# Second layer of the compression in pieces, slabs asked for early, state copies in pieces

## The chip, the cores and the metric

The kernel runs on one core of a Trainium2 chip. Times are device microseconds (us) of one execution. The core has a matmul engine (TensorE, in traces PE; its weight loads are PEld), VectorE (DVE), ScalarE (ACT), GpSimd (POOL) and a queue engine, SyncE (SP), which here only issues DMAs. Each engine works through its own program in order and waits on semaphores.

## What is computed

One step of a two-layer model for 256 prompt tokens and 8 sequences of 8 new tokens, 320 tokens of 1024 features in all, in float32. Layer 0: half a feed-forward block, a convolution module, half a feed-forward block. Then shared keys and values are made, and layer 1 attends to them. The part around the change, cut from the reference:

```python
def conv_module(h, prev, w_pw1, w_dw, b_dw, ln_g, ln_b, w_pw2):
    a, b = jnp.split(h @ w_pw1, 2, axis=-1)
    v = a * jax.nn.sigmoid(b)
    full = jnp.concatenate([prev, v], axis=1)
    c = depthwise_conv(full, w_dw) + b_dw            # 31 taps
    n = layernorm(c) * ln_g + ln_b
    return jax.nn.silu(n) @ w_pw2, full[:, -(CONV_W - 1):]

def compress(rows, w1, b1, w2, b2, pe):              # keys and values of 2048 cached tokens
    ch = rows.reshape(B, n16, 16, N_KV, HEAD_DIM)    # per sequence, 16 pages of a cache
    z = first[:, :-1] + second[:, 1:] + (b1 + pe * w1)
    return jax.nn.gelu(z) @ w2 + b2                  # @ w2: the second layer
```

The window state of each sequence (512 rows of 512 numbers) is also handed on, moved up by 8 rows, and the convolution's state likewise.

## The kernel before

**Matmuls in three parts.** A float32 product is made of three float32r products (lines 587 to 589) of a high and a low part: ScalarE copies the raw slab W[:, u] to its high part (`split`, L1081), VectorE subtracts to get the low part (`low`, L1423). Weights come in slabs of 1024 KB into W[:, 0] and W[:, 1] in turn; SP asks for a slab when the low part of its forerunner is made (`slabs`, L394), with a first pair that can have waits of its own (`first`).

**The convolution's stage.** `pw1` (8 slabs) gives the gated rows. Behind it TensorE starts on the compression while VectorE runs the 31 taps; then VectorE, ScalarE and two mean matmuls (`channel_mean`, L657) normalise the rows, SiLU follows, and `pw2` (4 slabs) reads them.

**The compression's loop.** For each of the 8 sequences, 8 tiles j. SP (for sequence 0 GpSimd) gathers 16 pages in two halves (`cached_halves`, `load_half`, L370), reading the page numbers from a table first (L364). Half 0 holds tiles 0 to 3, half 1 tiles 4 to 7; a half of the next sequence is asked for when GpSimd has read the last tile of the old one. Per tile ScalarE copies the high part (`cached_high`, L1159), GpSimd subtracts the low part (`cached_low`, L521), and TensorE runs 12 products of 512 columns (`cached_first`); four buffers of tiles go round. After the eighth tile ScalarE applies GELU for keys and for values (`cached_gelu`, L1172) into hgel, which lies in W[:, 1]. TensorE runs the second layer of sequence b - 1 behind tile 2 of sequence b (`cached_second`): two matmuls for keys (L700), then four times a bias matmul (L704) and a value matmul (L705). ScalarE brings the results out behind tile 5 (`cached_results`, L1177 and L1179).

**What sets the order.** pw2's slab 0 is asked for when the raw weights of the compression in W are used up; then SP stores the convolution's rows and runs all gathers; then it waits until the last sequence has passed the second layer (`kv_ready`, 2 * NB) and asks for slab 1. GpSimd stores the window state of all sequences by one DMA (L529) and the convolution's state by one (L532) when its last tile is done. After the loop ScalarE makes mean, squares, root, table loads and SiLU in that order; the first rows of pw2 wait for them.

**Around pw1's end.** ScalarE copies tiles 0 to 2 of sequence 0 and splits the first half of the compression weights (`w1_high`, L1209) between its work on the last two slabs of pw1; VectorE makes the low part (L1623) ahead of its work on the last slab (L1500, L1502, L1615, L1617).

## Time and profile before

| | |
|---|---|
| median of three runs | 1666.93 us (1665.25 to 1667.81) |
| the profiled execution | 1666.83 us, its span 1665.2 us |
| busy share of the span | TensorE 95%, VectorE 61%, ScalarE 37%, GpSimd 16% |
| mean granted TensorE clock | 0.958 |
| pw1's end, start of the compression | 304 to 309 us |
| sequences 1 to 7 of the compression | 349 to 544 us |
| pw2 | 552 to 604 us |
| 128 KB gather of the compressed cache, issue to landing | 2.3 us (median) |

A row of a timeline gives start, duration, engine, line, operation, the tiles written and read, the shape, and in brackets how long the engine stood idle before and what ended that. A granted clock of 1.00 is 2.4 GHz, 0.50 is 1.2 GHz.

### The profile page before, as it was taken

How to read it: one execution, taken by the hardware profiler on the slowest of the kernel's cores; microseconds unless marked ns; L12 is line 12 of the kernel's file. 1: busy time of each engine (PE TensorE's matmuls, PEld its weight loads, DVE VectorE, ACT ScalarE, POOL GpSimd, SP SyncE). 2: the span in 40 equal slices, each digit the busy share in tenths (PEclk: the TensorE clock that was granted, in tenths of full speed). 3: DMA queues.
4: the chain of work that ended last, by engine and by line, in shares of the span. 5: the costliest groups of instructions: out<-in, count | busy, mean ns of one | idle time of the engine just before them, and what ended most of it. 6: DMA issues, size and time to landing. Idle time of an engine off the chain costs nothing.

```text
span 1665.2 us, 29697 instructions
## 1 busy us (share of the span) xinstructions
PE 1587.5 (95%) x10651; PEld 1471.2 (88%) x10651; DVE 1007.7 (61%) x1899; ACT 619.6 (37%) x867; POOL 259.4 (16%) x286
## 2 busy tenths in 40 slices
PE   8999999899999499999999999999988888999997
PEld 7999999777777499999999999999755658999997
DVE  6666455699921476665554666544875655766654
ACT  5333334333333343333334333333653443433322
POOL 0000004367675000000001000000324440000000
PEclk9999999899999699999999999999799999999999
DMA  5445456255553534444485444445318873344343
GB/s 191 151 151 189 142 169 236 86 166 153 158 153 114 242 123 161 145 146 136 154 244 172 148 150 143 139 163 164 125 54 265 274 245 128 138 145 148 130 152 101
DMA packets 93280, 266.19 MB, mean 160 GB/s; under 512 B 12376, under 2 KB 61913, under 8 KB 77943
## 3 DMA queue, kind: packets, MB, share of 16 engines
q1 hardware_dynamic: 85655, 233.14, 41.8%
q0 software_dynamic: 7216, 27.73, 4.8%
q10 hardware_dynamic: 320, 4.19, 1.1%
q8 instruction: 49, 0.80, 0.2%
q14 instruction: 40, 0.33, 0.1%
HBM read 261.35 MB, written 12.64 MB: 165 GB/s over the span
## 4 chain that ended last, share of the span: by engine, by line
PE 88%; DMA 3%; DVE 2%; issue 2%; ACT 1%; SPq 1%; POOLq 1%; POOL 0%; DVEq 0%; ACTq 0%
PE PSA L587 26%; PE PSA L588 26%; PE PSA L589 26%; DMA W<-in_w_pw 2%; PE PSA L948 2%; PE PSA L856 1%; PE PSA L896 1%; DMA G_f<-in_cache_kv 1%; PE PSA L916 1%; PE PSA L865 1%; PE PSA L883 1%; PE PSA L705 1%; PE PSA L704 1%; POOLq L355 1%; PE PSA L736 0%
## 5 line engine op out<-in xcount | busy, mean ns | idle before, releaser
L587 PE MATMUL PSA<-H_f32r,S_f32r 128*128 128x320 f32 (+1 forms) x1888 | 603.1, 319 | 33.5 <-DVE S_f32r L1423 18.8
L588 PE MATMUL PSA<-H_f32r,S_f32r 128*128 128x320 f32 (+1 forms) x1952 | 624.3, 320 | 0.0
L589 PE MATMUL PSA<-H_f32r,S_f32r 128*128 128x320 f32 (+1 forms) x1888 | 598.8, 317 | 0.0
L1423 DVE TENSOR_TENSOR S_f32r<-W,S_f32r 128x2048 fp32r<-128x2048 f32 (+1 forms) x177 | 362.7, 2049 | 129.4 <-ACT S_f32r L1081 121.9
L1081 ACT ACTIVATE S_f32r<-W 128x2048 fp32r<-128x2048 f32 (+1 forms) x177 | 303.3, 1714 | 275.1 <-PE PSA L589 251.6
L587 PEld LDWEIGHTS PSA<-H_f32r,S_f32r 128*128 128x128 f32 x1888 | 362.9, 192 | 40.1 <-DVE S_f32r L1423 18.4
L588 PEld LDWEIGHTS PSA<-H_f32r,S_f32r 128*128 128x128 f32 x1952 | 374.8, 192 | 6.7
L589 PEld LDWEIGHTS PSA<-H_f32r,S_f32r 128*128 128x128 f32 x1888 | 362.5, 192 | 3.8
L588 PE MATMUL PSA<-G_f32r,S_f32r 128*128 128x320 f32 (+1 forms) x832 | 270.0, 324 | 0.0
L587 PE MATMUL PSA<-G_f32r,S_f32r 128*128 128x320 f32 x704 | 218.0, 310 | 0.0
L589 PE MATMUL PSA<-G_f32r,S_f32r 128*128 128x320 f32 x704 | 217.5, 309 | 0.0
L1116 ACT ACTIVATE tmp<-tmp 128x320 f32<-128x320 f32 x96 | 45.3, 472 | 439.1 <-DVE tmp L1500 439.1
L588 PEld LDWEIGHTS PSA<-G_f32r,S_f32r 128*128 128x128 f32 x832 | 157.6, 189 | 5.9
L1500 DVE TENSOR_TENSOR tmp<-PSA,stat 128x320 f32<-128x320 f32 x96 | 47.2, 491 | 179.4 <-PE PSA L589 178.5
L1650 DVE SCALAR_TENSOR_TENSOR PSA<-G_f,vec_table,PSA 128x64 f32<-128x64 f32 x480 | 140.1, 383 | 0.0
L587 PEld LDWEIGHTS PSA<-G_f32r,S_f32r 128*128 128x128 f32 x704 | 132.2, 188 | 0.0
L589 PEld LDWEIGHTS PSA<-G_f32r,S_f32r 128*128 128x128 f32 x704 | 132.2, 188 | 0.0
L587 PE MATMUL PSA<-rows_f32r,S_f32r 128*128 128x512 f32 x192 | 78.9, 411 | 7.8 <-DVE G_f L1617 4.9
L521 POOL TENSOR_TENSOR G_f32r<-G_f,rows_f32r 128x1024 fp32r<-128x1024 f32 x32 | 75.8, 2383 | 17.4 <-ACT rows_f32r L1159 17.4
L589 PE MATMUL PSA<-rows_f32r,S_f32r 128*128 128x512 f32 x192 | 77.5, 404 | 0.0
L1159 ACT ACTIVATE rows_f32r<-G_f 128x1024 fp32r<-128x1024 f32 x48 | 50.7, 1058 | 52.8 <-PE PSA L589 37.9
L359 POOL DMA_DIRECT2D G_f<-in_cache_kv x96 | 51.7, 539 | 83.9 <-PE PSA L948 48.7
(256 smaller groups left out, 1449.5 us busy)
## 6 DMA issues: line engine op xcount, KB each, us to landing
W<-in_w_up SPq DMA_DIRECT2D x87, 1024.0 KB, 4.8
W<-in_w_down SPq DMA_DIRECT2D x64, 704.0 KB, 4.1
G_f<-in_cache_cmp SPq DMA_DIRECT2D x224, 128.0 KB, 2.3
W<-in_w_pw SPq DMA_DIRECT2D x12, 1024.0 KB, 5.6
G_f<-in_cache_kv POOLq DMA_DIRECT2D x96, 128.0 KB, 4.4
G_f<-in_cache_keys SPq DMA_DIRECT2D x64, 128.0 KB, 3.3
W<-in_win_cache SPq DMA_DIRECT2D x16, 512.0 KB, 7.8
S_f<-in_cache_keys SPq DMA_DIRECT2D x64, 128.0 KB, 2.6
```

The source lines that it names most:

```text
L359: eng.dma_start(page[:, 4 * g + k, :], src).then_inc(loaded, 16)
L521: t = pool.tensor_tensor(lo[:, :, 0:NKV * P].rearrange("p c (n x) -> p c n x", x=32), STG[j // 4][:, :, j % 4, :, :].rearrange("p n c x -> ...
L587: pe.matmul(out, w[0], x[0], start=start, stop=False)
L588: pe.matmul(out, w[0], x[1], start=False, stop=False)
L589: return pe.matmul(out, w[1], x[0], start=False, stop=stop)
L948: mm = pe.matmul(PS[7][q * HD:q * HD + HD, branch * P:branch * P + P], PT[0:n, c * P + q * HD:c * P + q * HD + HD], v[:, q * P:q * P + P], ...
L1081: act.activation(flat_slab[u][HI][:, 0:ph.cols], flat_slab[u][RAW][:, 0:ph.cols], ACT.Copy) \
L1116: act.activation(tmp[:, u, :], tmp[:, u, :], func).then_inc(m["act_glu"], 1)
L1159: a = act.activation(hi[:, :, 0:NKV * P].rearrange("p c (n x) -> p c n x", x=32), STG[u][:, :, j % 4, :, :].rearrange("p n c x -> p c n x" ...
L1423: dve.tensor_tensor(lo, raw, hi, ALU.subtract).then_inc(m["lo_ready"], 1)
L1500: dve.tensor_tensor(tmp[:, u, :], PS[2 * u + gate][:, 0:T], stat[:, 2, :], ALU.mult) \
L1650: dve.scalar_tensor_tensor(o, x, w, o, ALU.mult, ALU.add).then_inc(m["conv_step"], 1)
```

## The change

hgel moves from W[:, 1] to tmp. So pw2's slab 1 needs no wait for the second layer, and SP asks for it right behind slab 0, ahead of the gathers. The second layer is cut: keys behind tile 1, two value groups behind tile 2, two behind tile 3; the bias matmuls go, and GpSimd adds the bias to all values of all sequences by one operation in the kv stage. The results come out behind tile 7. The window state is stored sequence by sequence, each behind that sequence's last tile on GpSimd. The norm's mean, centring, squares, second mean and root move ahead into the last two sequences; the last second layer uses another bank. Tiles 0 to 2 of sequence 0 are copied ahead of pw1's last pair of slabs.

```diff
-        hgel = area(W[:, 1, :], 0, 2, 512)
+        hgel = tmp[:, :, :].rearrange("p a t -> p (a t)")[:, 0:1024].rearrange("p (c n) -> p c n", c=2)
...
                 if first:
                     for u in range(2):
-                        if u and between:
-                            between()
                         for sem_, n in first[u]:
                             sp.wait_ge(sem_, n)
                         load(0, u)
+                if behind_first:
+                    behind_first()
...
-            for g in range(NKV):
-                sp.dma_start(b2v[0:1, g * HD:g * HD + HD], ins["b_cmp2"][1:2, :]).then_inc(m["misc_loaded"], 16)
+            sp.dma_start(b2v[:, :], ins["value_bias"]).then_inc(m["misc_loaded"], 16)
...
-                  first=[[(m["w1_low"], 2), (m["cst_summed"], 1)], [(m["kv_ready"], 2 * NB)]], between=cached_halves)
+                  first=[[(m["w1_low"], 2), (m["cst_summed"], 1)], [(m["w1_low"], 2)]], behind_first=cached_halves)
...
             for b in range(NB):
                 for j in range(KT):
                     cached_low(b, j)
-            pool.dma_start(outs[5].rearrange("b t c g d -> b (t c g d)")[:, 0:(WIN - NQ) * 512],
-                           ins["state_kv_win"].rearrange("b t c g d -> b (t c g d)")[:, NQ * 512:]) \
-                .then_inc(m["stored"], 16)
+                pool.dma_start(outs[5].rearrange("b t c g d -> b (t c g d)")[b:b + 1, 0:(WIN - NQ) * 512],
+                               ins["state_kv_win"].rearrange("b t c g d -> b (t c g d)")[b:b + 1, NQ * 512:]) \
+                    .then_inc(m["stored"], 16)
...
+            pool.wait_ge(m["kv_out"], 2 * NB)
+            pool.tensor_tensor(vc[:, :, :], vc[:, :, :], b2v[:, :].rearrange("p (a n) -> p a n", a=1).broadcast_to([P, NB, 256]),
+                               ALU.add).then_inc(m["vc_ready"], 1)
             pool.wait_ge(m["gate_logits"], 1)
...
-            def cached_second(b):
-                pe.wait_ge(m["gelu_ready"], 2 * b + 2)
-                pe.wait_ge(*((m["kv_out"], 2 * b) if b else (m["cst_ready"], 2)))
+            def cached_keys(b, bank=2):
+                pe.wait_ge(m["gelu_ready"], 2 * b + 1)
+                if bank == 2 and b == NB - 2:
+                    pe.wait_ge(m["mean_out"], 1)
+                if bank == 2:
+                    pe.wait_ge(*((m["kv_out"], 2 * b) if b else (m["cst_ready"], 2)))
...
-                for g in range(NKV):
-                    out = PS[2][:, 2 * P + g * HD:2 * P + g * HD + HD]
-                    pe.matmul(out, ones[0:1, :], b2v[0:1, g * HD:g * HD + HD], start=True, stop=False)
-                    mm = pe.matmul(out, hgel[:, 1, g * P:g * P + P], w2[:, 1, :], start=False, stop=True)
-                mm.then_inc(m["kv_ready"], 1)
+            def cached_values(b, gs, bank=2):
+                pe.wait_ge(m["gelu_ready"], 2 * b + 2)
+                for g in gs:
+                    mm = pe.matmul(PS[bank][:, 2 * P + g * HD:2 * P + g * HD + HD], hgel[:, 1, g * P:g * P + P], w2[:, 1, :],
+                                   start=True, stop=True)
+                if g == NKV - 1:
+                    mm.then_inc(m["kv_ready"], 1)
...
                     cached_first(b, j)
-                    if b and j == 2:
-                        cached_second(b - 1)
-                    if b == NB - 1 and j == 4:
+                    if b and j == 1:
+                        cached_keys(b - 1)
+                    if b and j in (2, 3):
+                        cached_values(b - 1, range(2 * j - 4, 2 * j - 2))
+                    if b == NB - 2 and j == KT - 2:
                         pe.wait_ge(m["kv_out"], 2 * b)
                         channel_mean((m["ssum_ready"], 1), 2)
+                    if b == NB - 1 and j == 4:
+                        channel_mean((m["ln_step"], 1))
...
-            channel_mean((m["ln_step"], 1))
-            pe.wait_ge(m["mean_out"], 1)
-            cached_second(NB - 1)
+            cached_keys(NB - 1, 6)
+            cached_values(NB - 1, range(NKV), 6)
             slabs("pw2", pair, first=rows_in())
...
+                pe.wait_ge(m["vc_ready"], 1)
                 value(2, 2, P, vc[:, b, :], first=True, last=True)
...
                 if b == 0:
+                    act.wait_ge(m["conv_stored"], 16 * (NB + 1))
                     act.wait_ge(m["cst_summed"], 1)
...
-                w1_high(0, PH["pw1"].end - 1 + CREDIT)
-
-            glu("pw1", None, ACT.Sigmoid, first_tiles)
+
+            glu("pw1", None, ACT.Sigmoid, lambda: w1_high(0, PH["pw1"].end - 1 + CREDIT), first_tiles)
...
-                    if b and j == 5:
+                    if b and j == KT - 1:
                         cached_results(b - 1)
-            seen.wait(act, m["mean_ready"])
-            act.activation(stat[:, 1, :], PS[2][:, 0:T], ACT.Copy).then_inc(m["mean_out"], 1)
-            act.wait_ge(m["rt_ready"], KT * (NB - 1) + 4)
-            for h in range(2):
-                seen.wait(act, m["cen_ready"])
-                act.activation(cen_sq[:, 4 * h:4 * h + 4, :], cen[:, 4 * h:4 * h + 4, :], ACT.Square).then_inc(m["sq_ready"], 1)
+                    if b == NB - 1 and j == 2:
+                        seen.wait(act, m["mean_ready"])
+                        act.activation(stat[:, 1, :], PS[2][:, 0:T], ACT.Copy).then_inc(m["mean_out"], 1)
+                    if b == NB - 1 and j == 4:
+                        act.wait_ge(m["rt_ready"], KT * (NB - 1) + 4)
+                        for h in range(2):
+                            seen.wait(act, m["cen_ready"])
+                            act.activation(cen_sq[:, 4 * h:4 * h + 4, :], cen[:, 4 * h:4 * h + 4, :], ACT.Square) \
+                                .then_inc(m["sq_ready"], 1)
+            root()
             cached_gelu(NB - 1, 0)
             split(PH["pw2"], 0, 0)
             cached_gelu(NB - 1, 1)
-            root()
             warm_up(ACT.Silu)
...
-            low(0, PH["pw2"].base + 1, PH["pw2"].cols)
             root()
             for h in range(4):
                 dve.tensor_tensor(cen[:, 2 * h:2 * h + 2, :], cen[:, 2 * h:2 * h + 2, :],
                                   stat[:, 2:3, :].broadcast_to([P, 2, T]), ALU.mult).then_inc(m["cen_scaled"], 1)
-                if h:
-                    rows_lo(h - 1, cen[:, h - 1, :])
-            for k in range(3, KT):
+            low(0, PH["pw2"].base + 1, PH["pw2"].cols)
+            for k in range(KT):
                 rows_lo(k, cen[:, k, :])
```

## Rows read from the trace of the kernel before

**Rows 1.** Windows by stage: stretch, length, busy time by engine, clock, DMA share, GB/s.

```profile
469.00:497.00 28.00, 28.00 (x121) 21.75 (x120) 0.00 (x0) 10.28 (x12) 19.54 (x9) 0.94 0.52 156
548.00:580.00 32.00, 10.04 (x48) 9.81 (x48) 9.59 (x15) 9.88 (x19) 0.00 (x0) 0.61 0.57 236
```

**Rows 2.** Waits of SP's queue: line, releaser, total us, times, longest.

```profile
SPq L394 <- PE PSA L705: 31.3, 1, 31.3
```

**Rows 3.** Chain of work that ended last, 540 to 610: start, us, what.

```profile
547.99 27.86 DMA W<-in_w_pw
575.86 1.92 ACT S_f32r L1081
```

**Rows 4.** Timeline of TensorE: last mean, first and last matmul of slab 0, slab 1.

```profile
543.41 0.70 PE L657 MATMUL PSA<-stat,const 128*128 128x320 f32 x2
...
551.94 0.61 PE L587 MATMUL PSA<-H_f32r,S_f32r 128*128 128x320 f32 x1 [3.99 <-DVE H_f32r L1563]
...
561.68 0.31 PE L589 MATMUL PSA<-H_f32r,S_f32r 128*128 128x320 f32 x1
580.15 0.64 PE L587 MATMUL PSA<-H_f32r,S_f32r 128*128 128x320 f32 x1 [18.16 <-DVE S_f32r L1423]
```

**Rows 5.** Timeline of ScalarE at the same place.

```profile
543.62 0.69 ACT L1172 ACTIVATE W<-PSA,cst 128x512 f32<-128x512 f32 x1 [0.30 <-PE PSA L589]
...
546.25 1.28 ACT L1074 ACT_TABLE_LOAD   x1
...
549.72 1.20 ACT L1251 ACTIVATE G_f<-G_f,vec_table 128x320 f32<-128x320 f32 x2 [1.97 <-DVE G_f L1674]
...
556.88 0.81 ACT L1259 ACTIVATE H_f32r<-G_f 128x320 fp32r<-128x320 f32 x2
```

**Rows 6.** Timeline of VectorE: the additions behind slabs 2 and 3 of pw2.

```profile
596.87 0.82 DVE L1530 TENSOR_TENSOR xT<-PSA,xT 128x640 f32<-128x640 f32 x1 [2.03 <-PE PSA L589]
...
603.91 0.82 DVE L1530 TENSOR_TENSOR xT<-PSA,xT 128x640 f32<-128x640 f32 x1 [2.03 <-PE PSA L589]
```

**Rows 7.** Timeline of SP: gathers of half 0, half 1 and the next half 0.

```profile
467.51 8.06 SPq L370 DMA_DIRECT2D G_f<-in_cache_cmp  x16
480.82 8.43 SPq L370 DMA_DIRECT2D G_f<-in_cache_cmp  x16
494.91 8.55 SPq L370 DMA_DIRECT2D G_f<-in_cache_cmp  x16
```

**Rows 8.** Timeline of TensorE in a second layer and behind it.

```profile
497.12 0.43 PE L704 MATMUL PSA<-b2v,ones 1*128 1x64 f32 x2
497.48 0.43 PE L705 MATMUL PSA<-w,W 128*128 128x64 f32 x2
...
499.89 0.65 PE L587 MATMUL PSA<-H_f32r,S_f32r 128*128 128x512 f32 x1
```

**Rows 9.** Windows behind a second layer, and at six transposes of the kv stage.

```profile
500.00:504.00 4.00, 4.00 (x12) 3.18 (x12) 0.00 (x0) 1.69 (x3) 2.11 (x1) 0.57 0.78 241
855.00:856.00 1.00, 1.00 (x11) 0.99 (x10) 0.67 (x2) 0.32 (x1) 0.00 (x0) 1.00 0.70 229
```

**Rows 10.** Timeline of ScalarE: a tile that waited for its gather.

```profile
491.16 1.06 ACT L1159 ACTIVATE rows_f32r<-G_f 128x1024 fp32r<-128x1024 f32 x1 [0.31 <-DMA G_f<-in_cache_cmp]
```

**Rows 11.** Window in which only GpSimd's queue, with the state's copies, moves data.

```profile
544.00:546.00 2.00, 1.71 (x11) 1.11 (x10) 1.64 (x1) 1.97 (x4) 0.00 (x0) 1.00 0.60 258
```

**Rows 12.** Timelines of ScalarE and TensorE at the start of sequence 1.

```profile
345.93 2.00 ACT L1159 ACTIVATE rows_f32r<-G_f 128x1024 fp32r<-128x1024 f32 x2 [9.37 <-DMA G_f<-in_cache_cmp]
...
349.45 0.50 PE L587 MATMUL PSA<-rows_f32r,S_f32r 128*128 128x512 f32 x1 [2.84 <-POOL G_f32r L521]
```

**Rows 13.** Timelines of SP, ScalarE and TensorE around pw1's end.

```profile
295.08 0.82 SPq L431 DMA_DIRECT2D W<-in_w_cmp_pairs  x2
...
301.01 1.90 ACT L1209 ACTIVATE S_f32r<-W 128x2048 fp32r<-128x2048 f32 x1
...
308.89 0.76 PE L587 MATMUL PSA<-rows_f32r,S_f32r 128*128 128x512 f32 x1 [4.91 <-DVE G_f L1617]
```

More of the change, by code:

```diff
@@ L201, in program @@
         w2 = sb("w2", P, 2, HD)
-        b2v = sb("b2v", 1, 256)
+        b2v = sb("b2v", P, 256)
         ones = sb("ones", 1, P)
@@ L315, in program @@
             pt_out o_copied o_turned o_out qbd_ready selb_loaded ptrow_loaded y_turned y_out pool_step
-            imp_taken V_used V_first_loaded x2_loaded act_step cold_ready half_loaded half_hi half_ready first_sum""".split()
+            imp_taken V_used V_first_loaded x2_loaded act_step vc_ready cold_ready half_loaded half_hi half_ready first_sum""".split()
         m = {n: sem(n) for n in names}
@@ L374, in sp_program, with slabs @@
         def sp_program(sp):
-            def slabs(name, load, first=None, started=False, between=None):
+            def slabs(name, load, first=None, started=False, behind_first=None):
                 ph = PH[name]
@@ L693, in cached_first @@
                         mm.then_inc(m["z_ready"], 1)
-            def cached_second(b):
-                pe.wait_ge(m["gelu_ready"], 2 * b + 2)
-                pe.wait_ge(*((m["kv_out"], 2 * b) if b else (m["cst_ready"], 2)))
+            def cached_keys(b, bank=2):
[4 more added lines that the diff above has]
+                    pe.wait_ge(*((m["kv_out"], 2 * b) if b else (m["cst_ready"], 2)))
                 h4 = hgel[:, 0, :].rearrange("p (q g n) -> p g q n", q=2, g=2)
                 for g in range(2):
-                    mm = pe.matmul(PS[2][g * HD:g * HD + HD, 0:2 * P], w2[:, 0, :], h4[:, g, :, :], start=True, stop=True)
+                    mm = pe.matmul(PS[bank][g * HD:g * HD + HD, 0:2 * P], w2[:, 0, :], h4[:, g, :, :], start=True, stop=True)
                 mm.then_inc(m["kv_ready"], 1)
-                for g in range(NKV):
-                    out = PS[2][:, 2 * P + g * HD:2 * P + g * HD + HD]
-                    pe.matmul(out, ones[0:1, :], b2v[0:1, g * HD:g * HD + HD], start=True, stop=False)
-                    mm = pe.matmul(out, hgel[:, 1, g * P:g * P + P], w2[:, 1, :], start=False, stop=True)
-                mm.then_inc(m["kv_ready"], 1)
+            def cached_values(b, gs, bank=2):
[5 more added lines that the diff above has]
+                    mm.then_inc(m["kv_ready"], 1)
             def first_mean():
@@ L1082, in split, with slabs @@
                     .then_inc(m["hi_ready"], 1)
-            def slabs(name, after, work=None, split_first=False, closing=None, between=None):
+            def slabs(name, after, work=None, split_first=False, closing=None, between=None, ahead_of_last=None):
                 ph = PH[name]
@@ L1095, in slabs @@
                             split(ph, i, u, 1)
+                if ahead_of_last:
+                    ahead_of_last()
                 for u in range(2):
@@ L1106, in act_program, with glu @@
             glus = [0]
-            def glu(name, after, func, between=None):
+            def glu(name, after, func, between=None, ahead_of_last=None):
                 warm_up(func)
@@ L1117, in glu @@
                 glus[0] += PH[name].n
-                slabs(name, after, work, between=between)
+                slabs(name, after, work, between=between, ahead_of_last=ahead_of_last)
             def root():
@@ L2065, in laid_out @@
     rows += [np.tile(a["b_cmp2"][0:1], (1, 2)), a.pop("pe_cmp").reshape(32, P), a.pop("w_dw").reshape(TAPS * KT, P)]
-    return {**a, "w_up": up, "w_down": down, "w_pw1": pw1, "w_pw2": wide(a.pop("w_pw2")[0]), "w_kv": wide(a.pop("w_kv")),
+    bias = np.tile(a["b_cmp2"][1:2], (P, NKV))
+    return {**a, "value_bias": bias, "w_up": up, "w_down": down, "w_pw1": pw1, "w_pw2": wide(a.pop("w_pw2")[0]), "w_kv": wide(a.pop("w_kv")),
             "w_q": wq, "w_gates": gates, "w_o": wo, "w_cmp_pairs": pairs, "w_cmp_steps": steps, "x_features": features,
```

16 lines of the change are left out of this document (8 added, 8 removed).

## Prediction

> **What bounds the kernel now.** The stage windows come first [rows 1]. In the compression loop (469 to 497) TensorE is busy for all 28.00 us at a granted clock of 0.94; ScalarE has 10.28 us and GpSimd 19.54 us of work. That loop is bound by TensorE, and what counts there is its own work and its clock. In 548 to 580 TensorE works 10.04 of 32.00 us at a clock of 0.61: a hole. The wait table of SP's queue says what opens it: SP stood 31.3 us at L394 for the last second-layer matmul, L705 [rows 2]. hgel lies in W[:, 1], so pw2's slab 1 may be asked for only when the last sequence has passed the second layer. The chain then shows that load as one piece of 27.86 us, and behind it ScalarE's split, 1.92 us [rows 3]. TensorE's timeline gives the hole's two edges: slab 0 of pw2 starts at 551.94, its last matmul at 561.68, slab 1 at 580.15 [rows 4].
>
> **The second slab of pw2.** Asked for right behind slab 0, ahead of all gathers but those of the first sequence, it lies in W long before it is used. What is late next? ScalarE's split of slab 1 stands behind the last H copy, which ends at 556.88 + 0.81 = 557.69 [rows 5]; the split takes 1.92 us, VectorE's low part 580.15 - 575.86 - 1.92 = 2.37 us [rows 3, 4], so slab 1 could start at 561.98, 10.0 us after slab 0 instead of 580.15 - 551.94 = 28.2 us. **Gain 18.2 us.** After the hole TensorE ran its first matmuls at half clock: three slabs took from 580.15 to 603.91, the last of them 603.91 - 596.87 = 7.04 us [rows 4, 6], so the first had 23.76 - 14.08 = 9.68 us. Without a hole it takes 7.04. **Gain 2.6 us.** Slab 2's buffer is released by VectorE before slab 1 runs, so its load has over 7 us; nothing else is due there.
>
> **Entry to pw2.** From the norm's last mean at 543.41 to slab 0 at 551.94 pass 8.53 us [rows 4]: mean, root, reciprocal, scaling, SiLU. Now that mean is taken behind tile 4 of the last sequence, with three tiles before the end, and the squares stand behind tile 4's copy on ScalarE. The mean's chain is then done when the last GELU is, and what is left behind TensorE's last tile is that GELU (0.7 us, from about 0.2 after the tile), one table load with its warm-up (546.25 to 549.72 - 1.97 = 547.75: 1.5 us), then SiLU start to first product, 551.94 - 549.72 = 2.2 us [rows 4, 5]: 4.6 us. The last sequence's keys and values fit under it. **Gain 3.9 us.** The mean itself goes into the loop, about **0.5 us back**.
>
> **The loop.** SP's gathers of half 0 start at 467.51 and 494.91: a period of 27.40 us per sequence [rows 7]. The second layer holds TensorE there until 499.89; a bias matmul and a value matmul take 497.48 - 497.12 = 0.36 us each [rows 8]. Four bias matmuls go: 1.45 us. After the block the granted clock is 0.57 over 500 to 504 [rows 9], in which 0.43 x 4 = 1.7 us are lost. In pieces no stretch of small matmuls is longer than 0.36 x 2, or about as much for the keys. The nearest row is the microsecond with a group of six transposes between slabs of the kv stage: the granted clock stays at 1.00 there [rows 9]. So I take the whole 1.7, with 0 as the other end; two more switches cost about 0.1 each. 1.45 + 1.7 - 0.2 = 2.95 us per sequence, seven times: **gain 20.6 us**, period 24.45.
>
> **Can the gathers follow a period of 24.45?** SP issues a half in 8.06 and 8.43 us, and from the end of one half 1 to the next half 0 (480.82 + 8.43 = 489.25 to 494.91) it needs 5.66 us, mostly reading page numbers [rows 7]. These are 22.15 us; the remaining 5.25 it waits for the buffer. So 2.3 us are left in the new period. ScalarE already waits 0.31 us for half 1 [rows 10], but its tile is used several tiles later. GpSimd needs 19.54 x 27.40 / 28.00 = 19.1 us [rows 1, 7] and less than one for the store's issue, below 24.45.
>
> **State copies in pieces.** The copy of 8 x 504 x 512 x 4 bytes = 8064 KB becomes eight of 1008 KB, issued by GpSimd behind tile 7 of a sequence, just when SP begins a gather; queued behind the issue on GpSimd is the next sequence's first low part, whose operands come later anyway. Before SP's loads joined it, the copy ran at 258 GB/s with a DMA share of 0.60 [rows 11]: a piece of 1.03 MB lasts 4.0 us and needs 0.60 x 4.0 = 2.4 us of all engines. No row shows a piece beside a gather. Bounds: 0 (they overlap) and 4.0 us (they take turns); I take 2.4, its engine time. Inside the loop that is about the slack of 2.3: **0.5 us lost**, between 0 and some 6 (at 4.0 us, 1.7 over the slack in six sequences, 10.2, less some 4 of tiles in advance). The first piece meets the one gather that is on the path: ScalarE waited 9.37 us for it at 345.93 and TensorE 2.84 us at 349.45 [rows 12]. There it costs its 2.4 us, and the early slab's issue on SP about 0.3: **2.7 us lost** (0.3 to 4.3).
>
> The Trainium skill (DMA: Bandwidth & Descriptors, "Why a DMA increments its semaphore by 16 and not by 1") says that a DMA is spread over the largest count of engines up to 16 that divides its slowest dimension not of size 1. By it the old copy of eight rows used 8 of 16 engines; the share of 0.60 is near that, not near 1. A piece is one row; the page has such a row spread only if software splits it. If it is, a piece is shorter than 4.0 us; if not, the slower rival below holds.
>
> **End of pw1.** TensorE waited 4.91 us to 308.89 for VectorE's last rows of the convolution, which stood behind the low part of the first compression weights; that part's split on ScalarE began at 301.01, behind three tile copies [rows 13] of 1.06 us [rows 10]. These copies now stand before the last pair of slabs, under ScalarE's idle time there. But the weights' load was asked for only at 295.08 [rows 13] and takes 1.05 MB / 258 GB/s = 4.1 us a slab at the rate of [rows 11], so the split can move to 299.2 at best: **gain 1.0 us** (0 to 1.8).
>
> **At no cost.** The bias addition on GpSimd is 2048 columns, twice a tile's 1024, so 2 x 19.1 / 8 = 4.8 us; it stands behind the stores of the kv rows, long before the query stage needs that queue, and its reader comes in the attention. Uncovered it would cost these 4.8 us. The wider bias load and the wait of the first GELU for the convolution's stores lie under other work: those stores are issued before the first gather, whose landing that GELU already follows.
>
> **Sum.** -18.2 - 2.6 - 3.9 + 0.5 - 20.6 + 0.5 + 2.7 - 1.0 = -42.6 us. The profiled execution took 1666.83 us, 0.1 below the median of 1666.93: 1624.2, and 1624.3 against the median. I put down 1624.
>
> **Rivals.** (a) The gathers become the bound: a piece delays a gather by its full 4.0 us, the period becomes about 26.2, and the sum loses 5.5 in the loop and 1.6 at the start: 1631. For it speak the slack of 2.3 and slab 1's load, which took 27.86 us beside this copy [rows 3]; against it, that the old copy was eight times as long. (b) The clock falls all the same, once per sequence: 7 x 1.7 = 12 us back, 1636; against it stands the kv stage [rows 9]. (c) The early slab does not help because something else holds slab 1 as long: 18.2 + 2.6 back, 1645; the rows leave only ScalarE and VectorE, worked out above. (d) **Slower than before:** a piece is carried by one DMA engine. Its 2.4 us of 16 engines are 38 us of one [rows 11], and every gather has a share of its bytes there. It decides from the point where a piece delays a half by 2.3 + 42.6/7 = 8.4 us; at 38 us each of seven sequences is 36 us longer: 1876. For it speaks that a piece is a single row; against it, that the old rows were carried together by more than one engine.
>
> **Chances.** Forecast 0.62, (a) 0.20, (b) 0.10, (c) 0.03, (d) 0.05. The range runs from 1618 (the pieces at their lower bounds, 2.9 us, pw1's best end, 0.8, and some 2 us for a slab 0 of pw2 that starts at full clock) to 1638, so that (a) and (b) lie in it, each with some 2 us; (c) and (d), 0.08, and some mis-sizing are left out. This kernel can be told from no change by about 0.2%. Faster by more 0.94, within 0.01, slower 0.05.
>
> **What would show it.** Starts of half-0 gathers 24.5 us apart (about 26.2 by (a) and by (b)); a clock of 1.00 in every stretch of the loop (b: 0.57 after a piece); ScalarE's waits for gathers short (a: several us in each sequence); about 10 us between the first two slabs of pw2 and no DMA piece in the chain there; some 4.6 us from the last tile to pw2. The prediction is wrong if TensorE has holes in the loop before the tiles of half 0.

## The result and the profile after

| | before | after |
|---|---|---|
| median of 4 runs | 1666.09 us | 1648.61 us |
| all runs | 1662.70 to 1667.81 | 1641.53 to 1656.87 |
| ratio, 95% interval | | 0.9899 (0.985 to 0.9949) |
| profiled execution, its span | 1666.83, 1665.2 us | 1649.92, 1648.2 us |

The change gains 17.5 us where 42.6 were forecast, and the time lies outside the range. Up to the end of pw2 the changed kernel is 28.1 us ahead; the first question is why not 42.6, the second where another 11 us go behind pw2.

The entry to pw2, in the timelines of TensorE and VectorE of the changed kernel (start, length, engine, line, operation; in brackets the idle time before it and what ended it). The lines of [rows 4, 6] answer to these:

```profile
540.03 0.65 PE L705 MATMUL PSA<-tmp,w 128*64 128x256 f32 x4
...
544.46 0.61 PE L589 MATMUL PSA<-H_f32r,S_f32r 128*128 128x320 f32 x1 [2.48 <-DVE H_f32r L1580]
...
554.39 0.41 PE L589 MATMUL PSA<-H_f32r,S_f32r 128*128 128x320 f32 x1 [1.33 <-DVE S_f32r L1440]
...
575.81 0.82 DVE L1547 TENSOR_TENSOR xT<-PSA,xT 128x640 f32<-128x640 f32 x1 [2.03 <-PE PSA L591]
```

Slab 1 starts 9.93 us behind slab 0 (before: 28.21), slab 0 starts 4.43 us behind the last tile, whose end is about where L705 starts (before: 8.53), and slab 3 is added 21.42 us behind the start of slab 1 (before: 23.76). These three steps came as forecast.

The loop did not. Its gathers in SP's timeline (half 0, half 1, the next half 0), which answer to [rows 7]:

```profile
469.97 9.09 SPq L370 DMA_DIRECT2D G_f<-in_cache_cmp  x16
479.24 11.35 SPq L370 DMA_DIRECT2D G_f<-in_cache_cmp  x16
496.15 8.05 SPq L370 DMA_DIRECT2D G_f<-in_cache_cmp  x16
```

The period is 26.2 us here, 26.9 on the mean of all sequences, against 27.4 before and 24.45 forecast. Half 1 takes 11.35 us instead of 8.4: GpSimd issues a piece of the state copy 0.2 to 1.6 us before it; over six sequences it takes 11.1 to 13.25, on the mean 12.1. Who waits is seen in the wait tables (total us, times, longest), first ScalarE's of before, then ScalarE's, TensorE's and SP's of the changed kernel, and in TensorE's and ScalarE's timelines:

```profile
ACT rows_f32r L1159 <- DMA G_f<-in_cache_cmp: 14.9, 6, 9.4
```

```profile
ACT rows_f32r L1173 <- DMA G_f<-in_cache_cmp: 73.8, 12, 15.6
...
PE PSA L589 <- POOL G_f32r L520: 20.2, 4, 9.1
...
SPq L370 <- POOL H_f32r L520: 2.9, 2, 2.5
```

```profile
352.53 0.79 PE L589 MATMUL PSA<-rows_f32r,S_f32r 128*128 128x512 f32 x1 [9.11 <-POOL G_f32r L520]
404.74 2.00 ACT L1173 ACTIVATE rows_f32r<-G_f 128x1024 fp32r<-128x1024 f32 x2 [12.25 <-DMA G_f<-in_cache_cmp]
408.27 0.80 PE L589 MATMUL PSA<-rows_f32r,S_f32r 128*128 128x512 f32 x1 [5.92 <-POOL G_f32r L520]
```

ScalarE waited 14.9 us in all for these gathers before, and TensorE once, for 2.8 us; now the wait runs through ScalarE's copy and GpSimd's low part to TensorE. SP, which waited 29.4 us in all for free buffers before, waits only 2.9 now: its queue has become the bound of the loop. TensorE's wait is the hole ahead of the tiles of half 0 that the prediction named as what would make it wrong. What happens to the transfers is shown by windows of one microsecond around the piece issued at 396.24 (the last two columns are the DMA share and GB/s):

```profile
396.00:397.00 1.00, 1.00 (x6) 0.82 (x5) 1.00 (x4) 0.00 (x0) 0.74 (x2) 1.00 0.85 245
397.00:398.00 1.00, 1.00 (x6) 0.80 (x5) 1.00 (x5) 0.00 (x0) 0.00 (x0) 1.00 1.20 342
398.00:399.00 1.00, 1.00 (x6) 0.79 (x5) 1.00 (x5) 0.00 (x0) 0.00 (x0) 1.00 2.16 813
399.00:400.00 1.00, 1.00 (x6) 0.83 (x5) 1.00 (x5) 0.00 (x0) 0.00 (x0) 1.00 0.22 67
400.00:401.00 1.00, 1.00 (x6) 0.83 (x5) 1.00 (x5) 0.00 (x0) 0.00 (x0) 1.00 0.39 124
401.00:402.00 1.00, 1.00 (x6) 0.75 (x4) 1.00 (x5) 0.00 (x0) 0.00 (x0) 1.00 0.69 237
402.00:403.00 1.00, 0.35 (x2) 0.00 (x0) 1.00 (x4) 0.00 (x0) 0.00 (x0) 1.00 0.29 88
403.00:404.00 1.00, 0.00 (x0) 0.00 (x0) 1.00 (x4) 0.00 (x0) 0.00 (x0) 1.00 0.10 36
```

The last three gather DMAs of half 0, issued at 396.37 to 397.40, land 5.0 to 7.3 us after their issue instead of 2.3; the last of them ends ScalarE's wait at 404.74. SP's first gather DMA of half 1, issued at 397.91, took 2.87 us to issue instead of 0.33, the second 2.60. The DMA table of 394 to 412 gives the piece's queue 15.5% of 18 us, or 2.8 us of all engines: near the 2.4 that the prediction took. The delay is larger than that.

### The profile page after: what moved, and what is told of

Read it like the earlier page. It is cut to its first block, busy times and chain, and to the rows that moved or that the text cites. A ratio compares the mean times of both kernels' runs of the same rounds, so it can differ in the third digit from the quotient of the medians.

```text
span 1648.2 us, 29574 instructions
## 1 busy us (share of the span) xinstructions
PE 1570.7 (95%) x10587; PEld 1454.7 (88%) x10587; DVE 1016.6 (62%) x1899; ACT 619.5 (38%) x868; POOL 266.6 (16%) x294
## 4 chain that ended last, share of the span: by engine, by line
PE 76%; SPq 6%; DVE 5%; issue 4%; DMA 4%; ACT 3%; POOL 1%; POOLq 1%; DVEq 0%; ACTq 0%
PE PSA L589 22%; PE PSA L591 22%; PE PSA L590 22%; SPq L370 5%; PE PSA L867 2%; PE PSA L959 2%; DVE S_f32r L1440 1%; SPq L364 1%; PE PSA L907 1%; DMA G_f<-in_cache_kv 1%; DMA G_f<-in_cache_cmp 1%; DMA W<-in_w_kv 1%; PE PSA L876 1%; PE PSA L894 1%; PE PSA L927 1%
## 5 line engine op out<-in xcount | busy, mean ns | idle before, releaser
L590 PE MATMUL PSA<-H_f32r,S_f32r 128*128 128x320 f32 (+1 forms) x1952 | 617.0, 316 | 0.0
L589 PE MATMUL PSA<-H_f32r,S_f32r 128*128 128x320 f32 (+1 forms) x1888 | 596.4, 316 | 19.5 <-DVE H_f32r L1580 6.2
L591 PE MATMUL PSA<-H_f32r,S_f32r 128*128 128x320 f32 (+1 forms) x1888 | 591.8, 313 | 0.0
L589 PEld LDWEIGHTS PSA<-H_f32r,S_f32r 128*128 128x128 f32 x1888 | 357.4, 189 | 26.0 <-issue 14.9
L590 PEld LDWEIGHTS PSA<-H_f32r,S_f32r 128*128 128x128 f32 x1952 | 369.6, 189 | 5.4
L591 PEld LDWEIGHTS PSA<-H_f32r,S_f32r 128*128 128x128 f32 x1888 | 357.2, 189 | 2.9
L589 PE MATMUL PSA<-G_f32r,S_f32r 128*128 128x320 f32 x704 | 218.1, 310 | 0.0
L591 PE MATMUL PSA<-G_f32r,S_f32r 128*128 128x320 f32 x704 | 217.6, 309 | 0.0
L1130 ACT ACTIVATE tmp<-tmp 128x320 f32<-128x320 f32 x96 | 45.3, 472 | 437.0 <-DVE tmp L1517 437.0
L589 PEld LDWEIGHTS PSA<-G_f32r,S_f32r 128*128 128x128 f32 x704 | 132.2, 188 | 0.0
L591 PEld LDWEIGHTS PSA<-G_f32r,S_f32r 128*128 128x128 f32 x704 | 132.2, 188 | 0.0
L589 PE MATMUL PSA<-rows_f32r,S_f32r 128*128 128x512 f32 x192 | 80.8, 421 | 23.3 <-POOL G_f32r L520 20.2
L591 PE MATMUL PSA<-rows_f32r,S_f32r 128*128 128x512 f32 x192 | 77.8, 405 | 0.0
L589 PEld LDWEIGHTS PSA<-rows_f32r,S_f32r 128*128 128x128 f32 x192 | 37.5, 195 | 36.1 <-POOL G_f32r L520 22.0
```

The lines of the kernel that those rows point to most:

```text
L589: pe.matmul(out, w[0], x[0], start=start, stop=False)
L590: pe.matmul(out, w[0], x[1], start=False, stop=False)
L591: return pe.matmul(out, w[1], x[0], start=False, stop=stop)
L1130: act.activation(tmp[:, u, :], tmp[:, u, :], func).then_inc(m["act_glu"], 1)
```

## Experiments

Lines in an experiment's profile lie a few behind those of the changed kernel (its L589 is L591 or so); those of E2 are near the lines of the kernel before. The total times spread, mostly in the prompt attention (E5), so small differences are read at fixed places. This table gives each profiled execution's distance from the kernel before, in us, at the end of VectorE's low part for pw2's last slab, for up10's eighth, and for the first slab of w_o behind the attention.

| kernel | pw2 | up10 | w_o | median, us |
|---|---|---|---|---|
| after | -28.1 | -22.2 | -14.6 | 1648.6 |
| after, second profile (E5) | -28.6 | -22.1 | -18.4 | 1644.7 |
| E1 copy in the attention | -49.0 | -45.1 | -46.0 | 1622.3 |
| E2 before, with pieces | -17.0 | -17.9 | -20.2 | 1646.2 |
| E3 pieces behind tile 2 | -46.3 | -42.6 | -37.9 | 1621.9 |
| E4 late request | -28.4 | -24.4 | -28.3 | 1636.8 |
| E6 E1, code shifted | -45.1 | -42.4 | -48.4 | 1618.2 |
| E7 pieces by SP | -45.5 | -40.9 | -39.2 | 1623.1 |
| E8 E1, one block | -47.4 | -41.2 | -33.8 | 1624.1 |
| E9 E1, code shifted far | -35.3 | -34.1 | -30.6 | 1634.3 (one run) |
| E10 E1, additions spread | -43.9 | -39.4 | -40.9 | 1618.9 |
| E11 pieces in 126 rows | -30.4 | -26.6 | -32.6 | 1637.9 |

The column pw2 holds a spread of its own: E1 and E10 have the same program up to there and differ by 5.1 us, since sequence 1 starts at 346.90 in one and at 352.25 in the other. The loop by itself repeats well. From sequence 1's first product to the end of the last tile it takes 187.0 to 188.1 us in the four profiles with pieces behind tile 7 (after, E4, E5, E11), and 170.8 to 172.2 in the seven others with the changed TensorE code.

**E1: the copy taken out of the loop.**

```diff
-                pool.dma_start(outs[5]...[b:b + 1, ...], ins["state_kv_win"]...[b:b + 1, ...])
...
             for u in range(NH):
                 weigh(u)
+                if u == 3:
+                    pool.dma_start(outs[5]...[:, ...], ins["state_kv_win"]...[:, ...]).then_inc(m["copied"], 16)
```

> The changed kernel, with the state copy taken out of the compression loop: one DMA of eight rows again, issued by GpSimd in the prompt attention, behind the weights of its fourth head, where the trace shows next to no transfers. Theory A (a piece of the copy lengthens SP's gather beside it and that gather's landing): halves are issued in 8.1 to 8.6 us again, half-0 gathers start some 24.5 us apart, TensorE's waits for low tiles in every second sequence go, and the time falls by 12 to 18 us from 1648.6, to about 1633. Theory B (the loop is held by something else that the change brought: the order of the second layer, the page numbers, GpSimd): half 1 still takes 11 to 13 us, the period stays at 26.9, the time at 1646 to 1650.

Measured: 1622.32 us, 0.9766 of before (0.9725 to 0.9808). SP's gathers and the start of sequence 1 on TensorE:

```profile
452.36 9.28 SPq L370 DMA_DIRECT2D G_f<-in_cache_cmp  x16
461.82 8.41 SPq L370 DMA_DIRECT2D G_f<-in_cache_cmp  x16
476.32 8.05 SPq L370 DMA_DIRECT2D G_f<-in_cache_cmp  x16
...
346.90 0.79 PE L591 MATMUL PSA<-rows_f32r,S_f32r 128*128 128x512 f32 x1 [4.15 <-POOL G_f32r L520]
...
519.11 0.65 PE L707 MATMUL PSA<-tmp,w 128*64 128x256 f32 x4
```

SP's wait table says for the buffers:

```profile
SPq L370 <- POOL H_f32r L520: 7.8, 9, 1.2
```

Half 1 is back at 8.4 us, the period is 23.96, and pw2 ends 49.0 us ahead of before. Theory A holds: the pieces held the loop. The gain of 26 us is above the 12 to 18 that were expected; 15.3 us of it are the loop's (172.21 instead of 187.50). Where the copy now lies, in a stretch of the attention that moved 1 to 2 GB/s before, it costs nothing that can be seen.

**E2: before, with the pieces alone.** The eight-row copy behind the loop is replaced by the piece behind each sequence.

> The kernel before, with one part of the change alone: the state copy in eight pieces, one behind each sequence. Theory A: half 1 is issued in 11 to 13 us instead of 8.4; SP's cycle is then 8.1 + 12 + 5.7 = 25.8 us, still under the period of 27.4, so the loop loses 0 to 8 us (late landings). The last slab of pw2's first pair, still asked for late, no longer meets the whole copy: it lands in about 5 us instead of 27.9, and TensorE's hole of 18 us goes with the 2.6 us at half clock behind it: 1666 - 20.8 + 0 to 8 = 1645 to 1653. Theory B (pieces are innocent in the loop): 1645. A rival on the slab (it is late because it is asked for late, whatever else is moved): the hole stays, 1664 to 1674.

Measured: 1646.17 us, 0.9888 (0.9869 to 0.9908): as much as the whole change. A half 1 in SP's timeline, and slabs 0 and 1 of pw2 in TensorE's:

```profile
484.45 11.63 SPq L370 DMA_DIRECT2D G_f<-in_cache_cmp  x16
...
555.55 0.60 PE L587 MATMUL PSA<-H_f32r,S_f32r 128*128 128x320 f32 x1 [3.67 <-DVE H_f32r L1563]
...
565.48 0.41 PE L587 MATMUL PSA<-H_f32r,S_f32r 128*128 128x320 f32 x1
```

The half is as long as in the changed kernel, so the pieces alone bring that. The loop, whose period is 27.4 us here, has room for it: 193.86 us against 193.96 before. And slab 1, asked for at 552.34, as late as before, lands at 559.20 and starts 9.93 us behind slab 0: the hole of 18 us closes without the early request.

**E4: the changed kernel, with the late request put back.**

```diff
-  first=[[(m["w1_low"], 2), (m["cst_summed"], 1)], [(m["w1_low"], 2)]], behind_first=cached_halves)
+  first=[[(m["w1_low"], 2), (m["cst_summed"], 1)], [(m["kv_ready"], 2 * NB)]], between=cached_halves)
```

> The changed kernel, with the early request of pw2's slab 1 undone: SP asks for it behind the last gather and the last second-layer product, as in the kernel before. If the slab was late because the whole state copy was moving beside it, it now lands in about 5 us, 4.3 us of split and low part follow, and slab 1 starts 0 to 5 us later than in the changed kernel: 1649 to 1654. If the early request is what closed the hole, slab 1 starts some 18 us later and the time is 1664 to 1670.

Measured: 1636.81 us, 0.9837 (0.982 to 0.9853). Slabs 0 and 1 in TensorE's timeline:

```profile
544.12 0.61 PE L589 MATMUL PSA<-H_f32r,S_f32r 128*128 128x320 f32 x1 [2.48 <-DVE H_f32r L1580]
...
554.05 0.42 PE L589 MATMUL PSA<-H_f32r,S_f32r 128*128 128x320 f32 x1 [1.15 <-DVE S_f32r L1440]
```

Again 9.93 us, and pw2 ends at the same place as in the changed kernel (-28.4, -28.1). The load behind the late request, from 542.12 to 548.94, is hidden behind ScalarE's work for slab 0. So the early request is worth nothing once the copy is not in the way (whether it alone would have closed the hole, with the whole copy behind the loop, no run shows); that this run is 12 us faster comes almost all from the prompt attention (-24.4 to -28.3, where the changed kernel lost 7.6).

**E3 and E7: the pieces at other places.** E3 issues them on GpSimd behind tile 2 of the next sequence; E7 on SP's queue, behind half 1 and ahead of the page numbers, in 16 rows.

```diff
-            for b in range(NB): ... pool.dma_start(<piece b>)      # behind tile 7
+                    if b and j == 2:                               # E3
+                        state_piece(b - 1)
...
+                    for piece in (b - 1,) if b < NB - 1 else (b - 1, b):      # E7, in cached_halves
+                        sp.dma_start(outs[5]...[piece, ...].rearrange("(r x) -> r x", r=16), ...)
```

> The changed kernel, with each piece of the state copy issued behind tile 2 of the next sequence instead of behind tile 7 (the last one still behind the loop). There SP has about issued half 1 and reads page numbers for 5.7 us, and a piece lasts about 5.5 us. Theory A with the place deciding: halves in 8.1 to 9 us, period 24.5 to 25.5, 1632 to 1638. Theory A with the place of no importance (a piece costs its 3 to 5 us wherever it lies in the sequence): 1646 to 1650. Theory B: 1646 to 1650, and half 1 takes 11 to 13 us without a piece beside it.

> The changed kernel, with the eight pieces of the state copy issued by SP instead of GpSimd, each behind half 1 of a sequence, ahead of the page numbers, and cut into 16 rows of 64512 bytes. If what costs is that a piece and a gather are on the engines at the same time, the piece now follows the gather in one queue and moves while SP reads page numbers: halves in 8.1 to 9 us, period 24 to 25, 1620 to 1630. If a piece costs its time in any order, because SP's queue has none left, the period is 26 to 27 and the time 1640 to 1650.

Measured: 1621.85 us (0.973, 0.9705 to 0.9754) and 1623.08 us (0.9754, 0.9703 to 0.9804). Half 0, half 1 and the next half 0 of E3, then of E7:

```profile
455.15 9.74 SPq L370 DMA_DIRECT2D G_f<-in_cache_cmp  x16
465.07 8.41 SPq L370 DMA_DIRECT2D G_f<-in_cache_cmp  x16
479.13 9.31 SPq L370 DMA_DIRECT2D G_f<-in_cache_cmp  x16
```

```profile
455.97 9.22 SPq L370 DMA_DIRECT2D G_f<-in_cache_cmp  x16
465.38 8.41 SPq L370 DMA_DIRECT2D G_f<-in_cache_cmp  x16
479.97 8.06 SPq L370 DMA_DIRECT2D G_f<-in_cache_cmp  x16
```

Both periods are 24.0 us with a piece in every sequence, and E3 is some 10 us faster than was expected of it. The place decides, not the bytes and not the queue: SP reads page numbers for 5.6 us per sequence, in which the DMA engines have nothing to do ([rows 7] held that gap; the DMA share is 0.00 from 473 to 476 in E1), and a piece of 2.8 us of engine time fits there (0.99 from 476 to 479 in E3). It fits closely: in E3 SP's waits for buffers are down to 1.6 us in all, from 7.8 in E1.

**E11: the changed kernel, with a piece in 126 rows of 8 KB.**

> The changed kernel, with each piece of the state copy cut into 126 rows of 8 KB instead of one row that moves as 16 packets of 64512 bytes, of some 2.7 us each. If a gather stands still because each engine is held for 2.7 us by one packet, small packets let it go on: a half beside a piece takes about 10 to 11 us instead of 11 to 13, and the time is 1636 to 1643. If a piece costs its bytes in any size of packet, or the longer descriptor list on GpSimd costs as much, halves stay at 11 to 13 us and the time at 1643 to 1650.

Measured: 1637.85 us, 0.986 (0.9804 to 0.9916), runs from 1633 to 1651. A half 1 in SP's timeline, and the queue of the piece beside it in the DMA table of 444 to 464 (packets, MB, share of 16 engines):

```profile
449.08 12.74 SPq L370 DMA_DIRECT2D G_f<-in_cache_cmp  x16
```

```profile
q0 software_dynamic: 32, 1.03, 15.7%
```

Halves beside a piece take 11.5 to 12.7 us, as in the changed kernel. But the new shape did not reach the transfers: a piece still moves as 32 packets, 16 of 64512 bytes and 16 of 4 bytes, and not as 126 rows of 8 KB. So neither theory was tested, and whether small packets would let the gather go on stays open. What E11 gives is the changed kernel's transfers once more: its loop takes 187.33 us, and its time is lower by what the prompt attention took (-26.6 to -32.6, where the changed kernel went from -22.2 to -14.6).

**E8: the second layer in one block again, on E1.**

```diff
-                    if b and j == 1:
-                        cached_keys(b - 1)
-                    if b and j in (2, 3):
-                        cached_values(b - 1, range(2 * j - 4, 2 * j - 2))
+                    if b and j == 2:
+                        cached_keys(b - 1)
+                        cached_values(b - 1, range(NKV))
```

> The kernel with the state copy in the prompt attention, and the second layer in one block again, all its matmuls behind tile 2 (the four bias matmuls stay out): the part of the change that spreads it over three tiles undone alone. The prediction priced the spreading at 1.7 us per sequence, for the clock that falls to 0.57 behind a block of small matmuls in the kernel before. If that is right, the granted clock falls in every sequence again, the period goes from 23.95 to about 25.6 us and the time from 1622.3 to about 1634. If the block without its bias matmuls is short enough, the clock stays at 1.00 and the time is 1620 to 1624.

Measured: 1624.08 us, 0.9752 (0.9714 to 0.9789). The block and the window behind it, which answers to [rows 9]:

```profile
479.52 0.65 PE L707 MATMUL PSA<-tmp,w 128*64 128x256 f32 x4
480.10 1.10 PE L713 MATMUL PSA<-w,tmp 128*128 128x64 f32 x8
```

```profile
479.50:483.50 4.00, 4.00 (x24) 3.17 (x24) 0.00 (x0) 1.06 (x1) 4.00 (x3) 1.00 0.82 241
```

The clock stays at 1.00, gathers of half 0 start 23.96 us apart, and the loop takes 172.03 us against E1's 172.21. Spreading the products over three tiles is worth nothing measurable; that the bias matmuls left the block was enough.

**E5: the changed kernel, once more.**

> The changed kernel once more, unaltered, for a second profile. Loop and kv stage belong to the program: halves beside a piece take 11 to 13 us again, the split of the last kv slab waits 8 to 12 us for its load. The prompt attention is expected to differ from one execution to the next: in the first profile of this kernel the granted clock stayed at 0.50 for some 45 us there, in the kernel before for some 20. If the length of that stretch is a matter of the execution, this profile's time differs from 1649.9 by half the difference of the two stretches; if it belongs to the program, the stretch is 40 to 50 us again and the time within 3 us of 1650.

Measured: 1644.73 us, 0.9857 (0.98 to 0.9914), profiled 1646.23. Loop and kv stage repeat within 0.5 us. The prompt attention does not: windows of 1165 to 1195 of the first profile, then of this one (the clock stands ahead of the DMA share).

```profile
1165.00:1175.00 10.00, 10.00 (x40) 7.20 (x36) 5.07 (x12) 4.10 (x15) 1.62 (x5) 0.50 0.01 2
1175.00:1185.00 10.00, 10.00 (x40) 6.75 (x39) 4.12 (x13) 4.25 (x15) 2.45 (x7) 0.50 0.00 1
1185.00:1195.00 10.00, 10.00 (x47) 6.63 (x46) 4.59 (x11) 4.20 (x18) 2.42 (x6) 0.62 0.00 0
```

```profile
1165.00:1175.00 10.00, 10.00 (x40) 7.23 (x37) 5.04 (x12) 4.10 (x15) 1.65 (x5) 0.50 0.01 2
1175.00:1185.00 10.00, 10.00 (x58) 6.48 (x58) 5.76 (x16) 5.31 (x21) 3.25 (x8) 0.80 0.00 1
1185.00:1195.00 10.00, 10.00 (x74) 7.21 (x70) 7.93 (x23) 7.52 (x31) 4.87 (x12) 1.00 0.00 0
```

Both reach this stretch at the same time and at half clock. This one leaves it at about 1179, the first at about 1193; the first is 3.8 us later behind the attention, which is about a quarter of the 14 us and not the expected half. So the length of that stretch is a matter of the execution. From q's last slab to w_o's first the twelve profiled executions with the change or a part of it took 230.9 to 244.5 us, before 236.9. The two profiles with the longest stretch at half clock there, 48 us in after and in E8, also have the longest attention, 244.5 and 244.4. What ends the stretch is not shown.

**E6, E9, E10: what is lost between pw2 and up10.** ScalarE's split of the last kv slab waits for its load in every kernel with the changed TensorE code, and not in before and E2; in the changed kernel that load stands in the chain that ended last, for 17.18 us from 831.82.

E6 and E9 put waits that are long satisfied into TensorE's code at pw1's end, which moves all its later code; E10 splits GpSimd's addition.

```diff
+            for _ in range(64):          # E6; 320 in E9
+                pe.wait_ge(m["misc_loaded"], 16 * 4)
             pe.wait_ge(m["evac_done"], outs_[0] + CREDIT)
...
-            pool.tensor_tensor(vc[:, :, :], ...)               # E10: moved from up10 to up01
+            for b in range(NB):
+                pool.wait_ge(m["lo_ready"], PH["up01"].base + 6 + b)
+                add = pool.tensor_tensor(vc[:, b, :], vc[:, b, :], b2v[:, :], ALU.add)
```

> The kernel with the state copy in the prompt attention, and 64 waits on a semaphore that has long been reached added to TensorE's program at the end of pw1, where it waits for VectorE anyway: they cost next to nothing there and move all later code of TensorE by 64 instructions. In the changed kernel and in the first three experiments built on it the split of the last kv slab waits 8.6 to 11.3 us for its load, and 4 to 6 us are lost in the kv stage; in the kernel before and in the one with pieces alone, whose TensorE code has 64 matmuls and weight loads more, it waits for TensorE only and nothing is lost. Theory A (an instruction load of TensorE falls among the loads of the stage and puts one DMA engine behind): the wait goes, 4 to 5 us are gained, 1622.3 becomes 1617 to 1619. Theory B (the stage is late for another reason of the change, the bias addition among them): the wait stays and the time is 1620 to 1624.

> The kernel with the state copy in the prompt attention, and 320 waits on a semaphore long reached added to TensorE's program at the end of pw1 (two of them make one instruction; the 64 waits of the earlier kernel moved TensorE's instruction load in the kv stage by 1.1 us only, from 4.8 to 5.9 us ahead of the request for the last kv slab, and the wait stayed at 10.0 us). Now that load should come some 5 to 11 us earlier than in the kernel without them, clear of the step loads before the last slab. Theory A (the instruction load puts one DMA engine behind): ScalarE's wait for the last kv slab falls from 10.7 us to below 6, and the kv stage loses less than 2 us instead of 3.8. Theory B: the wait stays at 8 to 11 us. The total is not what this run is for: the added waits may cost up to some 8 us where they stand.

> The kernel with the state copy in the prompt attention, and GpSimd's addition of the value bias in eight parts of 256 columns, one per slab from the seventh slab of up01 on, instead of one of 2048 columns at the start of up10. The prediction gave that addition no cost. In the changed kernel VectorE's product at the same time took 3.95 us instead of 0.49 and TensorE lost 1 to 2 us there. If the collision on VectorE is the cost, the loss between the last kv slab and the sixth slab of up10 falls by 1 to 2 us (1622.3 to about 1621; less than the runs spread, so it is read from the profile); parts of 0.6 us in up01 cost nothing. If it is not, the loss stays.

The DMA tables have instruction loads as queues of their own. Two of them lie near SP's request for the last kv slab: q14 (8 KB), 4.5 to 5.8 us ahead of it in all kernels with the changed code, and q8 (16 KB), which moved with the waits that were added, so it carries TensorE's code. In E1 one load of q8 comes 4.8 us ahead of that request (of 810.92) and the next 15.2 us behind it; with the added waits they come earlier, 5.9 us ahead in E6, and in E9 17.7 us ahead and 3.4 us behind (of 823.66). The rows of 805.6 to 806.6 in E1 and of 826.6 to 827.6 in E9 (queue: packets, MB, share of 16 engines):

```profile
q8 instruction: 1, 0.02, 9.0%
q14 instruction: 1, 0.01, 4.3%
```

```profile
q8 instruction: 1, 0.02, 8.5%
```

E6 measured 1618.17 us, 0.9727 (0.969 to 0.9765), but the wait stayed at 10.0 us: q8 had moved by 1.1 us only. That the time lies in theory A's range is luck, from the prompt attention. In E9 the last kv slab waits less, as theory A has it, but another slab waits instead. ScalarE's splits of the last kv slab and of the slab behind it, E1 and then E9:

```profile
827.60 1.91 ACT L1095 ACTIVATE S_f32r<-W 128x2048 fp32r<-128x2048 f32 x1 [10.73 <-DMA W<-in_w_kv]
833.14 1.91 ACT L1095 ACTIVATE S_f32r<-W 128x2048 fp32r<-128x2048 f32 x1 [2.88 <-DMA W<-in_w_up]
```

```profile
835.25 1.92 ACT L1096 ACTIVATE S_f32r<-W 128x2048 fp32r<-128x2048 f32 x1 [5.65 <-DMA W<-in_w_kv]
849.23 1.92 ACT L1096 ACTIVATE S_f32r<-W 128x2048 fp32r<-128x2048 f32 x1 [11.31 <-DMA W<-in_w_up]
```

The long wait went one slab further when the code loads moved. In E1 a code load lies 0.4 us ahead of the request for the second step load (w_cmp_steps, which ScalarE's queue moves beside the slabs), in E6 1.5 us ahead of it, in E9 the next code load within 0.2 us of the third's; in before and E2 the nearest one is 2.5 us away from such a request, and no slab waits for its load. So the wait goes with the place of the code loads, but a cause is not shown: the profile does not name DMA engines, so that one of them falls behind was not seen, and no version with the changed code is without the loss.

E10 measured 1618.92 us, 0.9717 (0.9686 to 0.9748). VectorE's product at the start of up10, in the changed kernel and in E10:

```profile
879.07 3.94 DVE L1532 TENSOR_TENSOR tmp<-tmp 128x320 f32<-128x320 f32 x1 [0.25 <-ACT tmp L1130]
```

```profile
863.62 0.49 DVE L1536 TENSOR_TENSOR tmp<-tmp 128x320 f32<-128x320 f32 x1 [0.25 <-ACT tmp L1134]
```

GpSimd's addition runs from 878.00 to 882.65 in the changed kernel, and VectorE's product ends 0.36 us behind it. The Trainium skill (SBUF — State Buffer, "SBUF: two separate sides") has it that VectorE, in an operation with two inputs from SBUF, and GpSimd share a pair of ports which the one that starts first holds for its whole instruction, while the other is blocked. These two rows agree. From up10's second slab to its eighth the changed kernel loses 1.7 us (-23.9 to -22.2), and eight of the ten profiles with the addition there lose 1.2 to 1.9; E3 and E9, late for their slabs at that point, lose nothing, nor does E10. Its eight parts of 0.73 us in up01 leave no mark. Over the whole stage E10 still loses 4.5 us against E1's 3.9, so it is the place that shows the gain, not the total.

E1, E3, E6 to E8 and E10 lie well below both kernels; E6 and E10 some 47 us below before and 30 below the change.

## Why the prediction was wrong

| term | forecast | measured |
|---|---|---|
| second slab of pw2 | -18.2 | -18.3 |
| clock behind the hole | -2.6 | -2.3 |
| entry to pw2 | -3.9 | -4.1 |
| end of pw1 | -1.0 (0 to -1.8) | -1.7 |
| loop without pieces, with the mean in it | -20.1 | -21.8 (E1) |
| pieces in the loop | +0.5 (0 to 6) | +15.3 |
| start of sequence 1 | +2.7 (0.3 to 4.3) | +4.8 |
| kv stage | not priced | +4.1 |
| GpSimd's addition | 0 | +1.7 |
| attention and behind | not priced | +5.3 |

Measured is the profiled execution. The loop is taken from the first product of sequence 1 to the end of the last tile: 193.96 us before [rows 4, 12], 187.50 after, 172.21 in E1. The end of pw1 is TensorE's restart, 307.20 against 308.89 [rows 13]; sequence 1 then starts at 352.53 against 349.45 [rows 12]. The column adds up to -17.0, the two profiled times differ by 16.9.

**The step that failed is "State copies in pieces", with the slack that it took from "Can the gathers follow a period of 24.45".** The pieces in the loop were put at 0.5 us, at most some 6, and cost 15.3. The mechanism was seen and stood as rival (a); its size was wrong on both sides. The slack of 2.3 us was worked out for a period of 24.45 and halves of 8.06 and 8.43 us. In E1 the period is 23.96 and some halves of 0 take 9.3; what SP really waits there is 7.8 us in all, 0.6 to 1.9 us per sequence, 1.3 on the mean. The delay by a piece was put at its engine time, 2.4 us; half 1 took 12.1 us instead of E1's 8.45, so it is 3.6. Over six sequences 3.6 - 1.3 makes 14 us of the 15.3. On TensorE they are three holes ahead of tiles, 5.92, 2.16 and 3.04 us, and half clock behind the first two (0.50 from 407.45 to 414.28 and from 462.06 to 465.48), which costs some 4.7 us (half of the 6.0 and 3.4 us that TensorE works there). The price of taking turns, 4.0 us, stood as a bound, but of its 10.2 us the prediction then took off "some 4 of tiles in advance". The runs show no such advance: a buffer that is filled late in every sequence has none left.

The start of sequence 1 is not explained by the first piece. From TensorE's restart behind pw1 to it pass 40.6 us before and 45.3 after, but also 40.3 to 44.9 in the seven runs of changed code without a piece there.

**What was right for a wrong reason.** The second slab's 18.2 us came, but E2 and E4 show that it was the copy beside the load that made it last 27.86 us [rows 3], not the late request [rows 2]. The prediction read both rows, and used the long load as evidence on pieces only. Likewise the 1.7 us of clock per sequence came from the end of the bias matmuls, not from spreading the rest (E8). The 0.2 us that the prediction took off for two more switches stands in no row, and E1 and E8 differ by 0.18 us over the whole loop.

**The rivals.** (b) did not happen: the clock is 1.00 over the sequence from 469.97 to 496.15. (c) did not, as the slab came. (d) did not: one row moved with 2.8 us of 16 engines' time and landed 5.5 us after its issue on the median; 45 us would have been one engine's. The Trainium skill (DMA: Bandwidth & Descriptors, "Why a DMA increments its semaphore by 16 and not by 1") says that software can split such a row so that it is spread; this one was. Up to 16 packets of a piece are in flight at once, and 8 of the old eight-row copy, so a piece meets a gather on all the engines, where the prediction had rightly read the old copy as on half of them.

**At no cost** failed for the bias addition. It was hidden from its reader, as argued, but not from its neighbour: VectorE's L1532 took 3.94 us beside it instead of 0.49. By the Trainium skill's rule on the shared ports, told above, these 4.65 us should have been laid beside VectorE's work and not beside the reader's. The other 9.4 us behind pw2, kv stage and attention, were not priced: the kv stage's loss could not be read from the rows of before, its cause stays open, and a range of 20 us did not allow for the attention, which took 244.5 and 240.6 us in two executions of one program.

## What to carry to other kernels

A queue's slack is to be counted in the new period, not in the old one, and what is put beside a nearly saturated gather costs more than its own transfer time: look first for a gap in that queue (here the page numbers) or a stage that moves nothing. When a load is slow, ask whether it was late or crowded before moving its request; one of the two fixes may be free. A long operation on one engine is not free because its reader is late: see what its neighbours do at that time. And where a transfer's shape is changed, read its packets in the new trace before reading the time (E11).

## What the runs showed of the hardware

- A 1.03 MB copy from GpSimd's queue, 2.8 us of all engines, moved in 16 packets of 64512 bytes, made SP's next gather DMAs take 2.87 and 2.60 us to issue instead of 0.33, and the three before them 5.0 to 7.3 us to land instead of 2.3; what holds SP's issue is open.
- One row of 1.03 MB moved with up to 16 packets in flight, eight rows with 8; 126 rows of 8 KB, one behind the other in memory, moved like the one row.
- With waits added to TensorE's code at 307 us, a wait of ScalarE of 10.7 us, some 500 us later, stood one slab further (11.3 us there, 5.7 left at the first); why is open.
- A stretch at half clock in the prompt attention ended about 14 us earlier in one execution than in another of the same program.
